# Half of the weight splits and one decay product moved from VectorE to GpSimd in a split-precision transformer stack

## The edit

Two things move. The subtraction of a weight unit is done by GpSimd for every second of the 158 split units: those with an even number among them, except unit 0. That makes 78 of them for GpSimd and 80 for DVE. What SP and PE wait for follows the table `LOW_OF`. And in the scan the keys' product with the decay is GpSimd's, the queries' product is DVE's, each over all 512 elements and into a tile of its own, and PE multiplies the two; the entries outside the mask are other numbers than before, and are not picked.

```diff
-    _by = "dve" if _u in SPLIT_OF else "ada"
+    _by = "ada" if _u not in SPLIT_OF else "dve" if SPLIT_OF[_u] % 2 == 1 or _u == 0 else "pool"
...
 # PE, level_scores
-                    eng.wait_ge(S["z"], decays_to(i))
+                    eng.wait_ge(S["q"], decays_to(i))
+                    eng.wait_ge(S["k"], decays_to(i))
...
-                            qq = kk = scr1[:, 2 + i % 2, h * SEQ:(h + 1) * SEQ]
+                            qq = scr1[:, 2 + i % 2, h * SEQ:(h + 1) * SEQ]
+                            kk = scr2[:, i % 2, h * SEQ:(h + 1) * SEQ]
...
 # DVE, level_queries
-                    last = tt(part(heads(z)), part(g_qk[:, 2 * half:2 * half + 2, 1 - side, :]), part(heads(e)), ALU.mult)
-                last.then_inc(S["z"], 1)
+                tt(scr1[:, 2 + i % 2, :].rearrange("p (h t) -> p h t", h=2), g_qk[:, 2 * half:2 * half + 2, 0, :],
+                   scr1[:, i % 2, :].rearrange("p (h t) -> p h t", h=2), ALU.mult).then_inc(S["q"], 1)
...
 # GpSimd, in its loop over u
+            def split(u):
+                eng.wait_ge(raw_sem[u % RING], 16 * (u // RING + 1))
+                eng.wait_ge(S["hi"], SPLIT_OF[u] + 1)
+                if u >= RING:
+                    wait_used(eng, u - RING)
+                eng.tensor_tensor(wl[:, u % RING, :], raw[:, u % RING, :], wh[:, u % RING, :].bitcast(F32),
+                                  ALU.subtract).then_inc(S["lo_pool"], 1)
...
+                for j in items_of(u):
+                    if items[j][1] != 7:
+
+                        half = items[j][0]
+                        eng.wait_ge(S["e"], decays_to(j))
+                        if j >= 2:
+                            eng.wait_ge(S["smm"], j - 1)
+                        eng.tensor_tensor(scr2[:, j % 2, :].rearrange("p (h t) -> p h t", h=2),
+                                          g_qk[:, 2 * half:2 * half + 2, 1, :],
+                                          scr1[:, j % 2, :].rearrange("p (h t) -> p h t", h=2), ALU.mult).then_inc(S["k"], 1)
+                for s in splits_at(u):
+                    if split_by(s) == "pool":
+                        split(s)
```

More of the change, by code:

```diff
@@ L272, in build @@
         names = (
-            "raw0 raw1 raw2 raw3 hi lo_dve used evac_act evac_dve "
+            "raw0 raw1 raw2 raw3 hi lo_dve lo_pool used evac_act evac_dve "
             "d_x0 d_x1 d_small d_tables d_causal d_wg d_u d_bias d_out d_grow d_gate "
@@ L276, in build @@
             "ysq yb ysd yh yl_pool yl_dve yl6 acc mturn "
-            "low lowe c_act f lf k_hg b diff e z smm pred hout hev hsq hst hsd hrs "
+            "low lowe c_act f lf k_hg b diff e q k smm pred hout hev hsq hst hsd hrs "
             "rope rmm rsum rdec rout rev rst rsd rrs y_src sq "
@@ L1062, in level_decays @@
                 if i >= 2 and items[i - 2][1] != 7:
-                    eng.wait_ge(S["z"], decays_to(i - 2))
+                    eng.wait_ge(S["q"], decays_to(i - 2))
+                    eng.wait_ge(S["k"], decays_to(i - 2))
                 m = LEVELS[lv] if lv < 7 else 128
```

## The program it belongs to

```python
def sq_relu_mlp(h, w1, w2):
    return jnp.square(jax.nn.relu(h @ w1)) @ w2

    # hgrn2_scan, for a chunk of 64 tokens
        bcum = jnp.cumsum(lfc, axis=2)
        diff = bcum[:, :, :, None, :] - bcum[:, :, None, :, :]
        decay = jnp.exp(jnp.where(mask[:, :, None], diff, -jnp.inf))
        scores = jnp.einsum('bhtd,bhsd,bhtsd->bhts', qc, kc, decay)
```

## The kernel as it stood

| | before |
|---|---|
| runs | 1048.74, 1050.29, 1050.42 us |
| the profiled execution's own time | 1048.74 us |
| its span in the trace | 1046.7 us |
| PE busy | 998.1 us, 95% |
| DVE busy | 669.5 us, 64% |
| ACT busy | 510.9 us, 49% |
| POOL busy | 25.6 us, 2% |
| DMA | 187.48 MB, mean 179 GB/s |

### Its profile

How to read it: one execution, slowest core, us unless ns; L and a number is a source line. 1 busy time by engine, 2 the same in 40 slices (tenths; PEclk the granted TensorE clock), 3 DMA queues, 4 the chain that set the end, 5 groups by cost and what they waited for, 6 DMA issues and landing times.

```text
span 1046.7 us, 16188 instructions
## 1 busy us (share of the span) xinstructions
PE 998.1 (95%) x6914; PEld 935.1 (89%) x6914; DVE 669.5 (64%) x825; ACT 510.9 (49%) x567; POOL 25.6 (2%) x22
## 2 busy tenths in 40 slices
PE   4998999899999999989999999997999999999986
PEld 3998999699999988989789999996999999989975
DVE  5679859767666757484767666657434677645453
ACT  6543564664435347354554344356344555445432
POOL 0000002100000000000200000000000000001000
PEclk8999999999999998988999999999999999999999
DMA  9743422747677673433437776792765544466511
GB/s 316 233 159 121 144 99 82 260 143 261 226 239 238 222 228 121 121 121 121 138 130 241 256 241 202 241 244 79 242 200 166 165 155 162 162 201 210 193 41 41
DMA packets 141291, 187.48 MB, mean 179 GB/s; under 512 B 5315, under 2 KB 125604, under 8 KB 141220
## 3 DMA queue, kind: packets, MB, share of 16 engines
q1 hardware_dynamic: 141204, 186.44, 54.8%
q10 hardware_dynamic: 16, 0.01, 0.0%
HBM read 185.37 MB, written 1.06 MB: 178 GB/s over the span
## 4 chain that ended last, share of the span: by engine, by line
PE 49%; DVE 3%; ACT 2%; issue 1%; DVEq 0%; ACTq 0%
PE bank L504 49%; DVE wl L909 1%; ACT wh L1436 1%; DVE arena L915 0%; DVE arena L909 0%; DVE arena L912 0%; ACT hh L1429 0%; PE bank L643 0%; PE bank L794 0%; DVE hl L909 0%; DVE x L915 0%; ACT arena L1429 0%; ACT L1429 0%; DVE yl L909 0%; ACT yh L1502 0%
## 5 line engine op out<-in xcount | busy, mean ns | idle before, releaser
L909 DVE TENSOR_TENSOR wl<-raw,wh 128x2048 fp32r<-128x2048 f32 x158 | 360.5, 2290 | 233.8 <-ACT wh L1436 156.5
L504 PE MATMUL bank<-hh,wh 128*128 128x256 f32 x1312 | 373.8, 289 | 5.3 <-DVE wl L909 5.3
L504 PE MATMUL bank<-hh,wl 128*128 128x256 f32 x1312 | 368.1, 285 | 0.0
L504 PE MATMUL bank<-hl,wh 128*128 128x256 f32 x1312 | 363.4, 284 | 1.3 <-DVE hl L909 1.2
L1436 ACT CAST wh<-raw 128x2048 fp32r<-128x2048 f32 x158 | 298.5, 1906 | 119.1 <-PE bank L504 116.3
L504 PEld LDWEIGHTS bank<-hh,wh 128*128 128x128 f32 x1312 | 251.8, 194 | 6.0 <-issue 5.7
L504 PEld LDWEIGHTS bank<-hh,wl 128*128 128x128 f32 x1312 | 251.7, 194 | 0.0
L504 PEld LDWEIGHTS bank<-hl,wh 128*128 128x128 f32 x1312 | 248.9, 193 | 2.3 <-DVE hl L909 2.1
L504 PE MATMUL bank<-wh,yh 128*128 128x512 f32 x432 | 169.0, 391 | 7.9 <-DVE yl L909 3.1
L504 PE MATMUL bank<-wl,yh 128*128 128x512 f32 x432 | 168.3, 390 | 0.0
L504 PE MATMUL bank<-wh,yl 128*128 128x512 f32 x432 | 168.1, 389 | 0.0
(11 more groups left out here) (160 smaller groups left out, 726.9 us busy)
## 6 DMA issues: line engine op xcount, KB each, us to landing
raw<-in_mlp_w SPq DMA_DIRECT2D x64, 1024.0 KB, 5.5
raw<-in_w_in SPq DMA_DIRECT2D x40, 1024.0 KB, 5.1
raw<-in_ev_w_in SPq DMA_DIRECT2D x20, 1024.0 KB, 5.5
raw<-in_w_ada SPq DMA_DIRECT2D x12, 1024.0 KB, 5.2
raw<-in_od_w_in SPq DMA_DIRECT2D x12, 1024.0 KB, 5.3
raw<-in_ev_w_out SPq DMA_DIRECT2D x6, 1024.0 KB, 4.8
raw<-in_od_w_out SPq DMA_DIRECT2D x4, 1024.0 KB, 5.0
raw<-in_w_o_conv SPq DMA_DIRECT2D x4, 1024.0 KB, 5.2
```

The costliest lines, as they stand in the source:

```text
L504: return eng.matmul(o, l, r, start=start, stop=stop, skip_group_check=True)
L909: return eng.tensor_tensor(o, x, y, op)
```

## Measured

Change in run time: +3.3%.

| | before | changed |
|---|---|---|
| median, us | 1049.51 (1043.55 to 1050.42, 4 runs) | 1083.80 (1080.69 to 1086.35, 4 runs) |
| ratio | 1 | 1.0334, 95% interval 1.0298 to 1.0370 |
| profiled execution, own time | 1048.74 | 1080.96 |
| its span | 1046.7 | 1079.0 |

The account below looks back on a forecast made before the run. PE was taken as the bound, busy 998.1 of 1046.7 us, so relieving DVE could gain about 8 us. The terms summed to 28.6 us on the profiled 1048.74, giving 1077.3; the forecast was 1078, range 1057 to 1101.

Parts of the forecast that it names:

- The exclusion: DVE instructions with two SBUF inputs and POOL instructions exclude each other for the whole instruction; exclusive time grows by 188 us.
- The price of 4.7 us for a split: A 2048-element subtraction on POOL, taken near the middle of 4.3 and 5.2 us, against 2.29 on DVE.
- Openings: Starts of the two MLPs: DVE's split ends later behind POOL's, +2.4 us each, +4.8 together; second mixer's opening +0.2.
- MLP rounds: Rounds of the MLPs: path ends 0.9 us before PE needs it, formerly 5; cost 0, bound +10 over ten rounds.
- The fourth rival: In the MLPs, a longer POOL split or another hold makes each round outlast PE's by 1 to 2 us: 1095-1105; 18 in 100.
- Third layer and end: Third layer's opening: POOL's split holds the last `hl` products, +4.2 us; kernel's end: DVE's split finishes behind POOL's, +1.0.
- Scan: Units 5 to 16: two units' exclusive work, 17.3 and 18.0 us, outlasts PE's need; +10 us, bounds -3 to +20.
- First output projection: Units 20 to 25: DVE spared 2.2 us, but POOL's split holds the retention gate's products 3.7; +1.5, between -2 and +3.
- Queries and keys: Second mixer, units 68 to 71: POOL's split holds the taps 4.7 us instead of DVE's 2.29; +2.3 (0 to 4).
- Gate of the second mixer: POOL's split at unit 78 holds the 8-element product, +2.9 us; 1.8 of split waits go; net +1.1 (0 to 2).
- Clock: New PE waits of 2 to 5 us should bring two more dips of the granted clock: +3 us (0 to 8).
- Rival 3: Only the serial places cost, 15 us together, and the first mixer's level stage nothing: 1064 us; 20 in 100.

## Afterwards

### Why the prediction was right, and where it was not

**The exclusion** was the step that carried the sign, and it held. It was read from two rows of the kernel before, and the runs with added work show it without anything else being moved. The price of 4.7 us for a split, put between 4.3 and 5.2, was 4.71 in the mean.

**Openings.** 2.4 us each were said; the first cost 2.3. At the second it was 3.8, of which PE's wait for `rs` is about the same 2.4 and the rest a stretch at half clock that before had not. At the second mixer's opening 0.2 was said, and PE's wait for `rs` grew from 0.8 to 2.4; in the table the clock hides it. The windows of the changed kernel (us, busy PE, PEld, DVE, ACT, POOL, then the granted clock), this stretch and the one of the rounds:

```profile
563.00:567.00 4.00, 4.00 (x24) 4.00 (x23) 1.06 (x2) 2.84 (x3) 0.00 (x0) 0.58 1.09 361
266.00:290.96 24.96, 24.96 (x167) 23.07 (x167) 17.69 (x21) 11.20 (x10) 9.23 (x2) 1.00 0.78 260
```

**MLP rounds.** Zero was said, with 0.9 us of slack left of 5. Zero it was, with 1.33 left: in the second row above PE has no gap, at a clock of 1.00. (The rounds stand 11.8 us later than in the earlier trace rows, so DVE's shares in the two windows are not to be compared.) The fourth rival falls for this kernel.

**Third layer and end.** 4.2 and 1.0 were said, 4.8 and 1.5 measured. DVE and POOL at the first, which answers the earlier trace rows (the hold to 731.3 in the prediction's sum should be 731.1, which makes its term 4.0):

```profile
752.97 4.21 DVE L911 TENSOR_TENSOR hl<-arena,hh 128x256 fp32r<-128x256 f32 x1
...
752.39 4.52 POOL L1707 TENSOR_TENSOR wl<-raw,wh 128x2048 fp32r<-128x2048 f32 x1 [23.96 <-ACT wh L1428]
```

**Scan: a term twice too large, and by the wrong reckoning.** I had compared periods: exclusive work of two units, 17.3 and 18.0 us, against what PE or DVE took before. The run with the splits alone shows that this reckoning charges what is free, since the splits cost 0.3 us there; DVE's embedding and differences lay beside them. The 5.4 us come from the keys' product and a split back to back. PE's waits for `scr` were to be over 10 us and came to 6.4 (2.1 for DVE's, 4.3 for POOL's).

**First output projection: 4.5 where I had 1.5.** The step that failed is the subtraction of 2.2 us for the split taken off DVE, and the 3.7 us for the hold. DVE, then POOL:

```profile
175.71 6.26 DVE L917 SCALAR_TENSOR_TENSOR arena<-arena,col 128x256 f32<-128x256 f32 x2
182.01 0.69 DVE L911 TENSOR_TENSOR arena<-arena 128x512 f32<-128x512 f32 x1
182.62 6.55 DVE L1199 RECIPROCAL arena<-arena 128x1024 f32<-128x1024 f32 x1
...
175.19 5.06 POOL L1707 TENSOR_TENSOR wl<-raw,wh 128x2048 fp32r<-128x2048 f32 x1
180.22 1.47 POOL L1712 TENSOR_TENSOR yl<-arena,yh 128x512 fp32r<-128x512 f32 x1
183.43 1.29 POOL L1712 TENSOR_TENSOR yl<-arena,yh 128x512 fp32r<-128x512 f32 x1 [1.74 <-ACT yh L1489]
```

Two products whose own length is 0.87 took 6.26, the first held by the split and the second by the `yl` right behind it, so the hold is 5.4, ahead of a reciprocal of 6.5 us on the path to the cast that PE waits for (4.3 us, 1.9 before). The split that DVE was spared gives 2.2 of these back. The rest is the clock, 0.50 in the window from 195 to 201 us, where before had none near.

**Queries and keys: 4.0 where I had 2.3.** I let 1.4 us of DVE's preparations lie beneath POOL's split because they have a single SBUF input. DVE, then POOL:

```profile
457.06 5.02 DVE L914 TENSOR_SCALAR arena<-arena,col 128x256 f32<-128x256 f32 x2
...
470.30 0.74 DVE L914 TENSOR_SCALAR arena<-arena,col 128x256 f32<-128x256 f32 x2
...
457.16 4.76 POOL L1707 TENSOR_TENSOR wl<-raw,wh 128x2048 fp32r<-128x2048 f32 x1 [11.60 <-ACT wh L1428]
```

The same two instructions take 0.74 us alone and 5.02 beside a split, a hold of 4.3. POOL's other split of this stretch, 476.37 to 480.88, holds the first of the six taps: they take 6.89 us from 476.48, where 2.70 is their own. Each hold stands in the place of a DVE split of 2.29, so the two cost 3.9 us, and 4.0 were measured, of which PE's wait for ACT grew by 3.4 (3.6 to 7.0). The term failed in the preparations that it took for relief. It does not add up as written either: with 4.7 less 2.29 less 1.4 for each of two splits, and 0.9 for a third of a chain of 2.70, it comes to 2.9 and not 2.3. It is not the number of inputs alone: the reciprocal above, one input too, has POOL's `yl` at 183.43 beside it, and both run at full length, 6.55 and 1.29 us. And a TENSOR_TENSOR with one input in PSUM, 1045.55 to 1046.23 of the changed kernel, has its 0.68 us beside POOL's split (1045.40 to 1050.11), while the next one, both inputs in SBUF, takes 4.40. What the two DVE instructions differ in is speed per element. In the kernel before a TENSOR_SCALAR takes 0.35 us for 256 elements and 0.75 for 1024, 0.5 ns for each further one; the two-input subtraction takes 0.69 for 512 and 2.29 for 2048, 1.0 ns each; the reciprocal takes 6.5 us for 1024. The Trainium skill names this condition in SBUF — State Buffer, section "Who interferes with whom": copies, casts and `tensor_scalar` of VectorE can enter a mode with both ports, and in it they contend with GpSimd, the second of the two waiting for the first to end. By it the 1.4 us should not have been taken off; the trace agrees, with the 5.02 us.

**Gate of the second mixer: 2.7 where I had 1.1.** The 8-element product `gc` took 2.79 us at 515.58, held by POOL's split, and PE waited 3.3 us for it where it had waited 0.6: the hold of 2.9 was nearly right, at 2.6. With it came a stretch at half clock, 519 to 523. The relief was put at 1.8 us, but PE's wait for a split at this place was 1.4 before, and 0.3 are left; the table has 1.5, of which these make 1.1.

**The ends of the MLPs were missing**, 2.4 us each in the run with splits alone; in the changed kernel the first came to 4.1, with a granted clock of 0.57 from 396 to 400 us behind PE's wait of 2.2. I had looked for places where DVE's queue holds a split that PE wants, and this one is a `yl` behind two holds in a row.

**Clock.** +3 us was said. The mean granted clock went from 0.982 to 0.976; each part of 1 - clock stands for twice that share of the span at 1.2 GHz, 38 us before and 52 after. Of 14 more microseconds at half speed at most 7 are lost, and less where PE would have waited anyway. Its share in the terms can't be parted further: the stretch from 414 to 421 us before is half as long after, the one at 445 has none in its place, and others are new. That is where the -2.9 and -1.5 of the table come from, as far as I can see; no run took the clock apart.

**On the whole** the forecast of 28.6 us came to 32.3 in the profiled execution by terms that erred both ways: 4.6 too much for the scan and 3 for a clock counted apart, against 3.0, 1.7, 1.6 and 1.4 too little at the places told above and 3.4 for the ends of the two MLPs. That the total came this near is luck: it was better than its parts. The bounds have a slip too: the high ends as listed, the MLP rounds' 10 among them, come to 1110 and not to 1107. Rival 3, which had the scan at nothing and only the serial places, is the better picture of the splits; it lacked the keys' product, the ends of the MLPs and the size of the holds, and so came out at 1064.

### What to carry to other kernels

Moving work from VectorE to GpSimd, when it reads two tensors in SBUF on either engine, was no relief here: DVE gave up 179 us of subtractions and its busy time fell by 7. Price such a move by the longest single instruction that can stand in front of each short one that the matrix engine waits for, and look where two such instructions come back to back; splits away from these places were free, 60 of them. If the move has to be made, cut the long instruction into pieces: four pieces halved the loss, though GpSimd then worked 29% longer and the rounds of each MLP, free before, took 3 us more.

### What the runs showed of the hardware that I had not expected

- A VectorE TENSOR_SCALAR with one SBUF tensor in float32 is held by GpSimd as well (two of them took 5.02 us instead of 0.74), a RECIPROCAL is not (6.55 us, with a `yl` of 1.29 us beside it).
- GpSimd's memset of 2048 elements (1.82 us) left VectorE's two-input subtraction alone (2.29 us, x158), but not the TENSOR_SCALAR. Of the run with memsets in 78 places, DVE and then POOL:

```profile
465.90 1.69 DVE L915 TENSOR_SCALAR arena<-arena,col 128x256 f32<-128x256 f32 x2
...
465.32 1.80 POOL L1715 MEMSET raw<- 128x2048 f32 x1 [17.07 <-DVE wl L912]
```

  It took 1.69 where 0.74 is its own, and ended 0.5 us after the memset. So a GpSimd instruction that only writes holds one kind of VectorE instruction and not the other. That the TENSOR_SCALAR reads a column of scalars beside its tensor is therefore not what makes it wait: a second input alone would have gone free beside the memset, as the subtraction did.
- GpSimd's 2048-element subtraction takes 4.71 us in the mean as one instruction and 6.1 as four (473.5 us over 78).
